# Context stream of the second block computed in pieces between the experts of the first

### What is the reference?

```python
def first_block(x, ...):                       # latents only
    for layer in range(2):
        h = h + hybrid_mixer(rms_norm(h), ...)          # retention and HGRN2 heads
        h = h + expert_choice_ffn(rms_norm(h), ...)     # 16 experts, 1024 -> 1024 -> 1024, 32 rows each
    return rms_norm(h)

def second_block(x, c, ctx, c_ctx, ...):
    for i in range(2):
        last = i == 1
        # six modulation vectors for each stream, from c and c_ctx through w_ada[i]
        h_lat = modulate(rms_norm(x), sh1, sc1); h_ctx = modulate(rms_norm(ctx), csh1, csc1)
        if i == 0: y_lat, y_ctx = pool_mixer(h_lat), pool_mixer(h_ctx)
        else:      y_lat = attention(queries of h_lat, keys and values of h_ctx and h_lat)
        x = x + gt1 * rms_norm(y_lat)
        x = x + gt2 * rms_norm(sq_relu_mlp(modulate(rms_norm(x), sh2, sc2), w_mlp_in[i], w_mlp_out[i]))
        if not last:
            ctx = ctx + cgt1 * rms_norm(y_ctx)
            ctx = ctx + cgt2 * rms_norm(sq_relu_mlp(modulate(rms_norm(ctx), csh2, csc2), w_mlp_in[i], w_mlp_out[i]))
    return x
```

### What was edited?

The context stream's work leaves the second block. Its pooling, feed-forward (in eight units of 512 hidden columns, each one item of `w_mlp_in` and one of `w_mlp_out`) and keys and values are placed as one unit of work each between an expert's gate/up and down matmuls, in plain float32, with 9 of 16 experts of each layer. The feed-forward's weights of layer 0 are thus loaded twice, once for each stream. While the experts run, slots 6 and 7 of the ring are used once and then hold the context's rows, so the ring is six slots deep. Between the two layers the context's rows and partial sums are stored to HBM and loaded again. The second block is 256 tokens wide throughout, and its first feed-forward has a ring of four slots for two. The core of the diff:

```diff
...
-RING2 = (2, 4)
+RING2 = 4
...
-MOE_PAIRS = ((6, 7), (4, 5), (0, 1), (2, 3))
+MOE_SLOTS = (6, 7, 4, 5, 0, 1, 2, 3)
+CTX_UNITS = 8
+CTX_MID = ({3: "pool", **{6 + n: n for n in range(8)}},
+           {**{3 + n: 8 + n for n in range(8)}, 13: "kv"})
...
+    cx = place("ctx_x", [P, NT, D])
+    cy = place("ctx_y", [P, NT, D])
+    cxn = place("ctx_rows", [P, NT, D])
+    cband = place("ctx_band", [P, 4, NT, S])
...
-    x4 = place("x4", [P, 2 * NT, D])
-    assert at[0] >= first_at
-    ys = place("y2", [P, 2 * NT, D])
+    x4 = place("x4", [P, NT, D])
+    assert at[0] == first_at
+    ys = place("y2", [P, NT, D])
...
-        pairs = itertools.cycle(MOE_PAIRS)
+        slots = itertools.chain(MOE_SLOTS, itertools.cycle(MOE_SLOTS[2:]))
         for e in range(NEXP):
-            for n in range(0, 6, 2):
-                for part, slot in enumerate(next(pairs)):
+            for n in (0, 2):
+                for part, slot in enumerate(sorted(itertools.islice(slots, 2))):
                     item(("moe", layer, e, n + part), slot, 1)
+            if e in CTX_MID[layer]:
+                item(("ctx", CTX_MID[layer][e]), next(slots), 1)
+            for n in (4, 5):
+                item(("moe", layer, e, n), next(slots), 1)
             for n in LATE_AFTER.get(e, ()):
-                if n == LATE_AFTER[e][0]:
-                    assert next(pairs) == (2, 3)
-                item(("late", layer, n), 2 + n % 2, 1)
+                item(("late", layer, n), next(slots), 1)
...
+            def ctx_pool_y():
+                w = wait_landed(pe, ("ctx", "pool"))[:, 0:2048].rearrange(
+                    "p (g k e) -> p g k e", g=4, k=2)
+                for b in range(4):
+                    freed(pe, ("cpool_d", b))
+                for t in range(NT):
+                    for half in range(2):
+                        name = ("cpool_y", t, half)
+                        ps = take(pe, name, 6 + half)
...
+            def ctx_hidden(n):
+                w = wait_landed(pe, ("ctx", n)).rearrange("p (c n) -> p c n", c=KC)
+                if n in (0, 8):
+                    for b in range(4):
+                        freed(pe, (("cxm", l), b))
+                for b in range(2):
+                    name = ("chid", n, b)
+                    ps = take(pe, name, 6 + b)
+                    for j in (2 * b, 2 * b + 1):
+                        for c in range(KC):
+                            ins = mm(ps[:, (j % 2) * S:(j % 2 + 1) * S],
+                                     w[:, c, j * P:(j + 1) * P], cxT[:, c, :],
+                                     start=c == 0, stop=c == KC - 1)
+                    if b == 1:
+                        fill_and_release(ins, name, ("ctx", n))
+                    else:
+                        fill(ins, name)
...
+            def ctx_output(n):
+                w = wait_landed(pe, ("ctx", n)).rearrange("p (c n) -> p c n", c=4)
+                for b in range(2):
+                    freed(pe, ("chid", n - 1, b))
+                for t in range(NT):
+                    for half in range(2):
+                        name = ("cout", n, t, half)
+                        ps = take(pe, name, 6 + half)
+                        for c in range(4):
+                            ins = mm(ps[:, :], chid[:, c, t * P:(t + 1) * P],
+                                     w[:, c, half * 512:(half + 1) * 512], start=c == 0,
+                                     stop=c == 3)
...
+            def ctx_kv():
+                w = wait_landed(pe, ("ctx", "kv")).rearrange("p (c n) -> p c n", c=KC)
+                for b in range(4):
+                    freed(pe, (("cxa", l), b))
+                for t in range(NT):
+                    name = ("ckv", t)
+                    ps = take(pe, name, 6 + t)
+                    for c in range(KC):
+                        ins = mm(ps[:, :], cxT[:, c, t * P:(t + 1) * P], w[:, c, :],
+                                 start=c == 0, stop=c == KC - 1)
...
+            def ctx_middle(e):
+                what = CTX_MID[l].get(e)
+                if what == "pool":
+                    ctx_pool_y()
+                elif what == "kv":
+                    ctx_kv()
+                elif what is not None and what % 2 == 0:
+                    ctx_hidden(what)
+                elif what is not None:
+                    ctx_output(what)
+            def ctx_after(e):
+                if (l, e) == (0, 2):
+                    ctx_pool_d()
+                elif (l, e) == (0, 3):
+                    ctx_gate_row(0)
+                elif (l, e) in ((0, 5), (1, 2)):
+                    ctx_transposes(("cxm", l))
+                elif (l, e) == (1, 3):
+                    ctx_gate_row(1)
+                elif (l, e) == (1, 12):
+                    ctx_transposes(("cxa", l))
+                elif (l, e) == (1, 14):
+                    ctx_turn_k()
...
                     if part == 0:
+                        ctx_middle(e)
                         turn_hidden(e)
                 down(e)
                 for n in LATE_AFTER.get(e, ()):
                     late_ada(n)
                 if e == max(LATE_AFTER) + 1:
                     late_columns(ADA_LATE[-1])
+                ctx_after(e)
...
-        def mlp(l, streams):
-            T = streams * S
-            tiles = streams * NT
+        def mlp(l):
+            T, tiles = S, NT
...
-        post_rows("rows_mix0", 2)
+        post_rows("rows_mix0", 1)
...
-        post_rows("rows_mlp0", 2)
-        for s in range(2):
-            transposes(("xm0", s), lambda t, s=s: xs2[:, 2 * s + t, :], xs2_ready,
-                       first=(4, 0)[s])
+        post_rows("rows_mlp0", 1)
+        transposes("xm0", lambda t: xs2[:, t, :], xs2_ready, first=4)
         for b in range(8):
             pe.wait_ge(bank_free[b], frees[b])
-        mlp(0, 2)
+        mlp(0)
...
-        transposes(("xa", 0), lambda t: xs2[:, t, :], xs2_ready, first=6)
+        transposes("xa", lambda t: xs2[:, t, :], xs2_ready, first=6)
         pe.wait_ge(S_("out_added"), out_done[1] + 8)
         for b in range(4):
             wait_turned(2 * b)
         for t in range(NT):
             for n in range(2):
                 project(t, n, ("q", n, t), 2 + 2 * n + t, ("mix2", 1, n), t == NT - 1)
-            if t == 0:
-                transposes(("xa", 1), lambda t: xs2[:, NT + t, :], xs2_ready, first=6)
-        for b in range(4):
-            wait_turned(2 * b)
-        for t in range(2 * NT):
-            project(t, 2, ("kv", t), 2 + t, ("mix2", 1, 2), t == 2 * NT - 1)
+        for t in range(NT):
+            project(t, 2, ("kv", t), 6 + t, ("mix2", 1, 2), t == NT - 1)
...
+                    act.wait_ge(S_("ctx_saved"), 32)
...
+                elif what in range(0, 16, 2):
+                    for b in range(2):
+                        name = ("chid", what, b)
+                        ps = full(dve, name)
+                        x_ = ps[:, :].rearrange("p (a t) -> p a t", a=2)
+                        some = chid[:, 2 * b:2 * b + 2, :]
+                        tick(ts(some, x_, 0.0, None, ALU.max))
+                        free(tt(some, some, x_, ALU.mult), name)
+                elif what in range(1, 16, 2):
+                    if (l, what) == (1, 9):
+                        dve.wait_ge(S_("ctx_y_landed"), 16)
+                    for t in range(NT):
+                        for half in range(2):
+                            name = ("cout", what, t, half)
+                            ps = full(dve, name)
+                            part = slice(half * 512, (half + 1) * 512)
+                            if what == 1:
+                                free(copy(cy[:, t, part], ps[:, :]), name)
+                            else:
+                                free(tt(cy[:, t, part], cy[:, t, part], ps[:, :], ALU.add), name)
...
-        def latents_first(t):
-            if t == NT:
-                add_branch("rows_mlp0", 0, 2, 0)
-            elif t == 2 * NT - 1:
-                normalise_x4(0)
-                even_modulated("xa", 0, 1, 0)
-                add_branch("rows_mlp0", 1, 0, 2)
-                normalise_x4(2)
-                even_modulated("xa", 1, 1, 0)
-        mlp(0, 2, latents_first)
+        def next_layer(t):
+            if t:
+                add_branch("rows_mlp0", 0, 1, t - 1, 1)
+                normalise_x4(t - 1, 1)
+            if t == NT - 1:
+                add_branch("rows_mlp0", 0, 1, t, 1)
+                normalise_x4(t, 1)
+                even_modulated("xa", 1, 0)
+        mlp(0, next_layer)
...
+            pool.wait_ge(weights_used, items[("moe", l, 0, 1)][1] + 1)
+            if l == 0:
+                g.dma_start(cx[:, :, :], ctx_x.rearrange("(t p) d -> p t d", p=P)).then_inc(
+                    S_("ctx_landed"), 16)
+                g.dma_start(cband[:, :, :, :].rearrange("p a b c -> p (a b c)"),
+                            bands).then_inc(S_("ctx_band_landed"), 16)
+                full(pool, ("cpool_d", 3))
```

(208 more changed lines are left out.)

362 lines of the change are left out of this document (202 added, 160 removed).

### Where does the old version spend its time?

How to read it: one execution, slowest core, us unless ns; L and a number is a source line. 1 busy time by engine, 2 the same in 40 slices (tenths; PEclk the granted TensorE clock), 3 DMA queues, 4 the chain that set the end, 5 groups by cost and what they waited for, 6 DMA issues and landing times.

```text
span 2272.5 us, 25648 instructions
## 1 busy us (share of the span) xinstructions
PE 1753.3 (77%) x10700; PEld 1163.7 (51%) x10700; DVE 810.7 (36%) x1152; ACT 509.2 (22%) x748; POOL 169.4 (7%) x70
## 2 busy tenths in 40 slices
PE   6897865666655789776655656577999999987998
PEld 5876522222221687652222222155888886456887
DVE  6566300000000656630000000055554545554766
ACT  5523100000000452310000000053221223243333
POOL 1323000000000133300000000031000000000000
PEclk9998788887787999888788887788999999998999
DMA  7365599999999636569999999931232224303551
GB/s 270 112 235 209 223 406 427 427 427 427 427 428 426 227 112 243 203 258 420 428 427 427 428 427 428 408 127 39 74 111 83 101 103 156 111 1 111 185 185 55
DMA packets 108795, 586.56 MB, mean 258 GB/s; under 512 B 4640, under 2 KB 5792, under 8 KB 83872
## 3 DMA queue, kind: packets, MB, share of 16 engines
q1 hardware_dynamic: 107376, 579.88, 63.4%
q0 software_dynamic: 896, 3.67, 0.4%
q10 hardware_dynamic: 432, 1.70, 0.2%
HBM read 584.19 MB, written 1.05 MB: 258 GB/s over the span
## 4 chain that ended last, share of the span: by engine, by line
PE 52%; DMA 34%; DVE 7%; ACT 5%; issue 1%; POOL 1%; SPq 0%; DVEq 0%; ACTq 0%; POOLq 0%
DMA ring<-in_w_up 22%; PE bank L482 11%; PE bank L483 11%; PE bank L484 11%; DMA ring<-in_w_down 8%; PE bank L820 5%; DMA ring_extra<-in_w_up 3%; PE bank L1019 2%; PE bank L640 2%; PE bank L855 1%; PE bank L1110 1%; ACT w_high L398 1%; PE bank L494 1%; DVE qdec L398 1%; DVE kdec L398 1%
## 5 line engine op out<-in xcount | busy, mean ns | idle before, releaser
L820 PE MATMUL bank<-ring,xeT 128*32 128x512 f32 x1408 | 247.4, 862 | 228.9 <-DMA ring<-in_w_up 228.9
L398 DVE TENSOR_TENSOR hid_e<-silu_g,bank 128x256 f32<-128x256 f32 x32 | 13.5, 421 | 808.2 <-ACT silu_g L398 808.2
L820 PEld LDWEIGHTS bank<-ring,xeT 128*32 128x32 f32 x1408 | 62.9, 146 | 401.2 <-issue 401.2
L398 ACT ACTIVATE silu_g<-bank 128x256 f32<-128x256 f32 x32 | 12.3, 384 | 798.8 <-PE bank L820 798.8
L482 PE MATMUL bank<-x_high,w_high 128*128 128x512 f32 (+1 forms) x512 | 175.1, 342 | 18.4 <-DVE x_low L398 13.4
L820 PE MATMUL bank<-ring_extra,xeT 128*32 128x512 f32 x640 | 109.0, 837 | 97.1 <-DMA ring_extra<-in_w_up 95.2
L398 POOL TENSOR_TENSOR w_low<-ring,w_high 128x2048 fp32r<-128x2048 f32 x26 | 120.7, 4643 | 799.8 <-ACT w_high L398 798.1
L484 PE MATMUL bank<-x_high,w_low 128*128 128x512 f32 (+1 forms) x512 | 176.1, 344 | 0.0
L483 PE MATMUL bank<-x_low,w_high 128*128 128x512 f32 (+1 forms) x512 | 175.8, 343 | 0.0
L1961 DVE TENSOR_TENSOR w_low<-ring,w_high 128x1024 fp32r<-128x1024 f32 x128 | 153.0, 1233 | 38.4 <-ACT w_high L1385 35.1
L1385 ACT ACTIVATE w_high<-ring 128x1024 fp32r<-128x1024 f32 x128 | 127.3, 1050 | 145.0 <-DMA ring<-in_w_mlp_in 66.0
(11 more groups left out here) (228 smaller groups left out, 2644.3 us busy)
## 6 DMA issues: line engine op xcount, KB each, us to landing
ring<-in_w_down SPq DMA_DIRECT2D x52, 2048.0 KB, 30.2
ring<-in_w_gate SPq DMA_DIRECT2D x44, 2048.0 KB, 29.1
ring<-in_w_up SPq DMA_DIRECT2D x44, 2048.0 KB, 33.6
ring<-in_w_ada SPq DMA_DIRECT2D x24, 2048.0 KB, 7.9
ring_extra<-in_w_gate SPq DMA_DIRECT2D x20, 2048.0 KB, 28.4
ring_extra<-in_w_up SPq DMA_DIRECT2D x20, 2048.0 KB, 32.9
ring<-in_w_in SPq DMA_DIRECT2D x18, 2048.0 KB, 9.9
ring<-in_w_mlp_in SPq DMA_DIRECT2D x16, 2048.0 KB, 8.9
```

Source lines behind the costliest of these rows:

```text
L398: self.ins, self.mine = op(*args, **kw), "none"
L820: ins = mm(ps[32 * j:32 * j + 32, :], xeT[:, g % 2, c, i * CAP:(i + 1) * CAP], w[:, :, k, j, :, :], start=c == 0, stop=c == KC - 1, skip_g ...
```

### How long did it take before?

| what | value |
|---|---|
| median of 3 runs | 2275.39 us (2274.06 to 2277.22) |
| profiled execution, its own time | 2274.26 us |
| its span in the profile | 2272.5 us |
| TensorE busy | 1753.3 us (77%) |
| VectorE, ScalarE, GpSimd busy | 810.7, 509.2, 169.4 us |
| moved from and to HBM | 584.19 MB read, 1.05 MB written, mean 258 GB/s |
| chain that ended last, by engine | TensorE 52%, DMA 34%, VectorE 7%, ScalarE 5% |
| mean granted TensorE clock | 0.878 |

### What did the forecast say?

The prediction took full DMA engines to bound the expert stretches and TensorE the second block. It summed 2275 - 205 saved + 108 added to about 2176 us, range 2140 to 2222 us.

### Faster or slower?

New time over old: 0.968, so faster.

The changed kernel took 2202.5 us (median of 4 runs, 2201.53 to 2203.42) against 2274.98 us before: ratio 0.968, 95% interval 0.9663 to 0.9697. It is 72.5 us faster; 99 us were forecast, and the time lies inside the range of 2140 to 2222 us.

A forecast was written before the change was run, and what follows sets the result against it.

The forecast's parts named there:

- 205 saved: Second block, on TensorE's chain: the forecast total of time removed by taking the context's work out, 205 us.
- 108 paid: Expert stretches, where DMA is full: the forecast total of time added by 43.5 MB of loads and stores, 108 us.
- The first feed-forward falls to the length of the second, which is already 256 tokens wide: Second block: the first feed-forward, 356 us at 512 tokens, comes down to the second's 185 us, 171 us gone.
- Two of the six projections go: Second block's attention: two of six projections in a 41.22 us piece disappear, 14 us saved.
- The latents' norm no longer hides: Second block, before attention: the latents' norm is no longer covered by context matmuls, 6 us given back.
- TensorE's added work should fit: Expert stretches: an expert with a 13.7 us unit holds 31.4 us of matmuls, against some 35 us of DMA.
- the rival that the units run at half clock: Expert stretches: units take 27 us each, the DMA queue runs dry, about 2340 us; slower in all had 0.07.
- pooling's products halve: Start of the second block: pooling's two products, 14.7 and 13.8 us, halve, 14 us saved.
- the context's norms and gate rows go: Second block: the context's norms and gate rows leave the chain, an estimated 12 us more saved.
- the added bytes at the rate of the loads: Expert stretches: 43.5 MB more cost 102 us at 426 GB/s or 119 us at 365 GB/s, taken as 108 us.
- the low bound of 365 GB/s: Expert stretches: slower rate assumed for strided weight rows, from 95/0.26, making the added 43.5 MB cost 119 us.

### Why the prediction came within its range, and which steps of it failed

The main cause of the measured outcome is a trade between two full engines. The second block's first feed-forward was 356.4 us of unbroken TensorE work at 512 tokens (356.38 us busy) and became 183.9 us at 256 tokens (183.82 us busy): 172.5 us gone, from a stretch that TensorE set. The context's half of it was paid for among the experts in bytes: those stretches had their DMA engines full before (share 1.01 at 426 GB/s), and grew by 56.6 and 59.8 us. With the context weights' bytes cut by 31.2 MB alone, the changed kernel took 2139.0 us, 63.5 us less than with them; with the matmuls of the context units cut alone, it took 2198.3 us, and the expert stretches kept their length within 0.5 us although TensorE did 146 us less in the span. Net: 193 us saved, 121 paid, 72.5 us faster. The forecast was 205 saved, 108 paid, so it was too high by 12 us on the one side and too low by 13 on the other.

Point by point:

- "The first feed-forward falls to the length of the second, which is already 256 tokens wide" (171 us): measured 172.5. The second was a price tag already in the profile.
- "Two of the six projections go" (14 us): 14.6. Eight became six, as the line with six had a piece of two ahead of it (15.51 us), and 1.75 of the 14.6 us are transposes that went too. "The latents' norm no longer hides" (6 us back): 8.0.
- "TensorE's added work should fit" under the loads: held. A hidden unit and an output unit took 13.8 us each, the price of full clock, and the rival that the units run at half clock, 27 us each, and dry the DMA queue (2340 us) fell with it. The margin was thin, though: with the bytes cut, cutting the matmuls too gave 14 us more (2139.0 to 2124.9), so the units had come within reach of setting the pace, by their matmuls or by the slots that these hold.
- The step that failed on the saving side: pooling's products halve (14 us) and the context's norms and gate rows go (an estimate of 12 us more), together 26 us in the stretch from the experts to the feed-forward. Measured 16.6. The changed program also moved the high and low split of the feed-forward's first weight item behind the residual sums, where it stood on the chain. With that split put ahead of the pooling's evictions, the kernel took 2191.5 us, and the stretch was 26.0 us shorter than before the change. I had read what the diff deletes and not where it leaves what stays. That it then came to just 26.0 us is in part luck: pooling's products went from 28.5 us to 17.2 and saved 11.3, not 14, as the first of them took 10.05 us at a granted clock of 0.71 after 7.9 us of idle TensorE (14.70 us at 0.94 before, straight behind other products). What made up the other 14.7 us was not taken apart.
- The step that failed on the price side was the added bytes at the rate of the loads, 43.5 MB at 365 to 426 GB/s, taken as 108 us. It erred in its parts. Bytes: 513.6 us at 420 GB/s less 457.0 us at 426, and 516.3 at 422 less 456.5 at 423, are 21.0 and 24.8 MB, 45.8 together; four loads of constants that the second block had issued itself (2.0 MB) now come among the experts, at 1470 to 1508 us. Rate: the low bound of 365 GB/s, from a GB/s figure divided by its busy share in a stretch with idle DMA, was not the rate of the same rows in a full queue. Of the eight intervals between experts with feed-forward items in layer 0, five took 34.3 to 34.5 us (the other three 36.7 to 37.3), with items of w_mlp_in in 2 KB rows and of w_mlp_out in 4 KB rows alike; seven items of 2.1 MB in 34.4 us are 427 GB/s. At 422 GB/s, 45.8 MB are 108.5 us: the forecast's figure by luck, two errors that cancel.
- What the forecast left out of the price: the ring six slots deep in place of eight. Alone, in the kernel before, it made the expert stretches 3.5 and 3.3 us longer and the time 2280.5 for 2276.3 us. If the two add, bytes and ring are 115.3 of the 116.4 us that these stretches grew by; the changed kernel with a ring of eight was not run.
- Left open: the mixer between the two expert stretches took 280.9 us for 276.1, where the forecast had nothing. With the context units' matmuls cut it took 278.3, with their bytes cut 280.6, with both 281.1, with the split moved 278.8, and with the shallow ring alone, in the kernel before, 276.0. So no run ties these 2 to 5 us to the units or to the ring, and none isolates their cause. Attention behind the projections took 2.6 us longer (granted clock 0.90 for 0.93), also without a cause shown.

The rate's error can be told from a page too. The Trainium skill, "DMA: Bandwidth & Descriptors", Specifications, puts the smallest transfer for line rate at 512 B. The trace agrees as far as it goes: 2 KB rows ran in the full queue at 427 GB/s.

### What carries over to other kernels?

Work moved under a stretch whose DMA is full cost its bytes here and nothing for its arithmetic, which fitted the time that the loads left. Price such work as bytes over the rate which that very stretch shows, not over a rate scaled from a half-idle one. After such a cut, look for what the removed work used to hide, the first weight preparation and the first norm above all, and move it forward; moving the weight split was worth 11 us here, next to a gain of 72.5. And read a chain of waits through a ring with care: here it named TensorE more often after (59% for 52%), while cutting 146 us of TensorE work left the expert stretches as they were.

### What did the hardware show that I had not expected?

The added matmuls brought part of their own time along. In eight experts with units TensorE was granted 0.91 of its clock with the units' matmuls and 0.80 with them cut. The experts' gate and up products averaged 784 ns with the units and 851 ns with the matmuls cut: with the gaps filled, TensorE was at its upper level (2.4 GHz) for more of the time. The chain shows units that follow an expert's products without a gap and take 13.8 us each, with loads between them:

```profile
545.70 5.96 PE bank L847 x32
551.66 1.92 PE bank L904 x8
553.59 13.83 PE bank L977 x64
567.43 12.94 DMA ring<-in_w_up
580.50 5.45 PE bank L847 x32
585.95 0.59 PE bank L826 x4
586.54 13.75 PE bank L995 x32
600.31 14.52 DMA ring<-in_w_up
```

At the start of the second block VectorE's operations took longer beside GpSimd's. The kernel after, VectorE's norm operations on 1,024 columns:

```profile
1605.01 2.31 DVE L423 SCALAR_TENSOR_TENSOR x<-h,rinv,final_g_row 128x1024 f32<-128x1024 f32 x1
1607.62 2.99 DVE L423 SCALAR_TENSOR_TENSOR x<-h,rinv,final_g_row 128x1024 f32<-128x1024 f32 x1
1610.91 2.45 DVE L423 TENSOR_SCALAR xs<-x,rinv 128x1024 f32<-128x1024 f32 x1
1613.66 2.28 DVE L423 TENSOR_SCALAR xs<-x,rinv 128x1024 f32<-128x1024 f32 x1
```

GpSimd's at the same time:

```profile
1604.34 1.90 POOL L423 TENSOR_TENSOR diag<-consts_sb,gate_col 128x1024 f32<-128x1024 f32 x1
1606.41 6.40 POOL L423 TENSOR_TENSOR ring<-ring,gate_rows 128x1024 f32<-128x1024 f32 x2 [0.17 <-POOL diag L423]
...
1613.50 1.89 POOL L423 TENSOR_TENSOR diag<-consts_sb,gate_col 128x1024 f32<-128x1024 f32 x1
```

and the kernel before, the same VectorE operations, of which only the third ran beside a GpSimd operation on 1,024 columns (1487.70 to 1489.60):

```profile
1484.69 1.28 DVE L398 SCALAR_TENSOR_TENSOR x<-h,rinv,final_g_row 128x1024 f32<-128x1024 f32 x1
1486.28 1.28 DVE L398 SCALAR_TENSOR_TENSOR x<-h,rinv,final_g_row 128x1024 f32<-128x1024 f32 x1
1487.87 2.28 DVE L398 TENSOR_SCALAR xs<-x,rinv 128x1024 f32<-128x1024 f32 x1
1490.45 0.75 DVE L398 TENSOR_SCALAR xs<-x,rinv 128x1024 f32<-128x1024 f32 x1
```

Operations of 1.28 and 0.75 us take 2.3 to 3.0 us beside GpSimd. The first, third and fourth of them end 1.08, 0.55 and 0.55 us after the GpSimd operation that they overlap. The four stand on the chain; against 1.28, 1.28, 0.75 and 0.75 us they are 6.0 us longer, and 4.4 us longer than in the kernel before, where one of them met the same. There GpSimd first issued five loads, from 1484.06 to 1486.9 us; the changed kernel issues its constants' loads among the experts, so GpSimd starts its own work earlier against the norm. That this order is the reason is a reading of the rows: no run moved it. The Trainium skill, "SBUF — State Buffer", section "SBUF: two separate sides", describes the port pair that the two engines share as an exclusive lock: when a VectorE operation has two SBUF inputs and the GpSimd operation reads SBUF, the later one waits for the whole instruction. The first row agrees: that operation, which reads `h` and `final_g_row`, began at 1605.01, inside the GpSimd one that ran from 1604.34 to 1606.24, and ended 1.08 us after it, 0.2 us short of the 1.28 us that it takes alone.
